# Hybrid layer on eight cores: norm factors multiplied into the split weights, x split as it lands

**Profiler page.** One profiled execution on the slowest core, in us unless ns is written; L12 is line 12 of the kernel. 1 busy time (PEld: TensorE's weight loads), 2 busy tenths in 40 slices (PEclk: granted clock), 3 DMA queues, 4 the chain that ended last, 5 costly groups with the idle time before them and its releaser, 6 DMA issues.

```text
span 449.0 us, 7095 instructions; the slowest of 8 cores (421.6 to 449.0 us)
## 1 busy us (share of the span) xinstructions
PE 410.9 (92%) x2675; PEld 366.8 (82%) x2675; DVE 192.5 (43%) x598; ACT 151.5 (34%) x282; POOL 62.5 (14%) x74
## 2 busy tenths in 40 slices
PE   0798699959999999999999799999999999999993
PEld 0697588738998865778777689999999999999992
DVE  1944427675776877877536722431001000010003
ACT  2634445554554566446225635421001000000000
POOL 2343322201112122122316000000000000000000
PEclk9979999989999999999989999888888888888887
DMA  6878158821301108100019947977777776700001
GB/s 189 260 219 232 65 142 279 240 66 47 95 0 50 47 5 178 20 2 0 4 37 293 334 157 231 316 253 221 217 219 231 218 224 217 234 0 1 1 0 53
DMA packets 23498, 62.82 MB, mean 140 GB/s; under 512 B 4552, under 2 KB 8488, under 8 KB 23464
## 3 DMA queue, kind: packets, MB, share of 16 engines
q1 hardware_dynamic: 21376, 60.21, 44.6%
q10 hardware_dynamic: 2088, 2.16, 1.5%
HBM read 61.11 MB, written 1.24 MB: 139 GB/s over the span
## 4 chain that ended last, share of the span: by engine, by line
PE 40%; issue 40%; DVE 8%; POOL 4%; ACT 4%; DMA 2%; SPq 1%; POOLq 0%; DVEq 0%; ACTq 0%
PE wide L1399 11%; PE wide L1390 6%; PE wide L1391 6%; PE wide L1392 6%; POOL x_gain L833 3%; DMA x_in<-in_x_p 2%; ACT junk L694 2%; PE wide L1668 2%; PE wide L1661 2%; PE wide L1538 1%; PE wide L1555 1%; PE wide L1477 1%; ACT probs_T L765 1%; SPq L533 1%; POOL row_scale_col L823 1%
## 5 line engine op out<-in xcount | busy, mean ns | idle before, releaser
L1390 PE MATMUL wide<-w_hi_lo,x_hi_lo 128*128 128x512 f32 (+3 forms) x216 | 85.5, 396 | 23.8 <-DVE w_hi_lo L918 11.6
L1391 PE MATMUL wide<-w_hi_lo,x_hi_lo 128*128 128x512 f32 (+3 forms) x216 | 82.8, 383 | 0.0
L1392 PE MATMUL wide<-w_hi_lo,x_hi_lo 128*128 128x512 f32 (+3 forms) x216 | 82.3, 381 | 0.0
L1390 PEld LDWEIGHTS wide<-w_hi_lo,x_hi_lo 128*128 128x128 f32 (+1 forms) x216 | 41.3, 191 | 33.6 <-issue 25.0
L1392 PEld LDWEIGHTS wide<-w_hi_lo,x_hi_lo 128*128 128x128 f32 (+1 forms) x216 | 41.0, 190 | 8.7
L1391 PEld LDWEIGHTS wide<-w_hi_lo,x_hi_lo 128*128 128x128 f32 (+1 forms) x216 | 41.2, 191 | 7.5
L694 ACT ACTIVATE junk<-score,key 128x1024 bf16<-128x1024 f32 x32 | 36.7, 1146 | 21.9 <-DVE key L1007 18.1
L1399 PE MATMUL wide<-h_gained,w_raw_x 128*128 128x144 f32 x272 | 41.0, 322 | 0.0
L1399 PEld LDWEIGHTS wide<-h_gained,w_raw_x 128*128 128x128 f32 x272 | 40.4, 222 | 0.0
L1399 PE MATMUL wide<-f,w_raw_mid 128*128 128x144 f32 x224 | 32.8, 318 | 0.0
L1399 PEld LDWEIGHTS wide<-f,w_raw_mid 128*128 128x128 f32 x224 | 32.6, 219 | 0.0
(11 more groups left out here) (264 smaller groups left out, 668.0 us busy)
## 6 DMA issues: line engine op xcount, KB each, us to landing
w_raw_mid<-in_w_blocks SPq DMA_DIRECT2D x30, 512.0 KB, 5.9
w_raw_x<-in_w_blocks SPq DMA_DIRECT2D x27, 512.0 KB, 4.7
w_raw_late<-in_w_blocks SPq DMA_DIRECT2D x15, 512.0 KB, 4.8
w_raw_high<-in_w_blocks SPq DMA_DIRECT2D x10, 512.0 KB, 5.7
w_raw_early<-in_w_blocks SPq DMA_DIRECT2D x10, 512.0 KB, 8.0
x_in<-in_x_p SPq DMA_DIRECT2D x6, 512.0 KB, 6.7
w_raw_low<-in_w_blocks SPq DMA_DIRECT2D x4, 512.0 KB, 9.0
w_key_raw<-in_w_key SPq DMA_DIRECT2D x4, 328.0 KB, 8.3
```

The source lines that it names most:

```text
L1390: nc.tensor.matmul(out, lhs[0], rhs[0], start=first, stop=False)
L1391: nc.tensor.matmul(out, lhs[0], rhs[1], start=False, stop=False)
L1392: return nc.tensor.matmul(out, lhs[1], rhs[0], start=False, stop=last)
```

**Old kernel.**

- time: 453.19 us
- profiled execution: 450.8 us, span 449.0 us (core 1, the slowest; the others 421.6 to 448.4)
- busy: PE 410.9, DVE 192.5, ACT 151.5, POOL 62.5 us
- granted TensorE clock, cores 0 to 7: 0.914 0.912 0.976 0.979 0.978 0.972 0.979 0.975
- transfers: 62.82 MB, mean 140 GB/s

**Task.**

```python
def rms_norm(x, gain):
    y = x * lax.rsqrt(jnp.mean(x * x, axis=-1, keepdims=True) + EPS)
    return y * gain

def hybrid_layer(x, ret_s0, past_k, past_v, past_ki, w_in, w_out, w_up, w_down, ...):
    a = rms_norm(x, g_pre_mix)                        # x: 1024 prompt rows, or 16 per sample
    rq, rk, rv, rg, aq, ak, av, iq, ik, iw = split(a @ w_in)
    o_ret, s_new = retention_mixer(rq, rk, rv, rg, pos, ret_s0, chunk)
    o_att = sparse_attend(aq, iq, iw, pos, k_all, v_all, ki_all, rel_bias, n_sel)  # top-k of index scores
    mix = concatenate([o_ret, o_att]) @ w_out
    h = x + rms_norm(mix, g_post_mix)
    f = square(relu(rms_norm(h, g_pre_ffn) @ w_up)) @ w_down
    return h + rms_norm(f, g_post_ffn), s_new, ak, av, ik
```

**Patch.** ScalarE and VectorE multiply by the factors as they split weights (two operations of 512 columns per block, as each 128-row chunk of the weights has its own factor), and the x tiles are split unmultiplied, straight from where they landed. The blocks of keys and values are laid out by chunk. Only the core's own rows are still multiplied by GpSimd. x has five places; all x tiles are issued ahead of the first weight blocks. Squares, sums and means come one tile later in the order of ScalarE, VectorE and TensorE. VectorE makes the low part of two blocks that GpSimd made, and copies the sample's keys between two sums of the scores.

```diff
-    x_in = place("x_in", [P, 3, DC, P])
-    x_gain = place("x_gain", [P, 2, DC, P])
+    x_in = place("x_in", [P, X_RING, DC, P])          # X_RING = 5
...
-            nc.scalar.activation(part(0, b), raw(b), ACT.Copy).then_inc(w_hi, 1)
+            for i, c in split_chunks(b):
+                op = nc.scalar.activation(part(0, b)[:, i], raw(b)[:, i], ACT.Copy, scale=gains[:, 0, c:c + 1])
+            op.then_inc(w_hi, 1)
...
-            kind.tensor_tensor(part(1, b), raw(b), part(0, b).bitcast(F32),
-                               ALU.subtract).then_inc(w_lo[by_pool(b)], 1)
+            for i, c in split_chunks(b):
+                op = nc.vector.scalar_tensor_tensor(part(1, b)[:, i], raw(b)[:, i], gains[:, 0, c:c + 1],
+                                                    part(0, b)[:, i].bitcast(F32), ALU.mult, ALU.subtract)
+            op.then_inc(w_lo, 1)
...
             def tile_in(k):
-                if 3 <= k < OWN:
-                    sp.wait_ge(x_gained, x_count(k - 3))
-                    sp.wait_ge(x_squared, k - 2)
+                if X_RING <= k < OWN:
+                    sp.wait_ge(x_lo, x_count(k - X_RING))
+                    sp.wait_ge(x_squared, k - X_RING + 1)
...
-            tile_in(1)
-            tile_in(2)
-            for k in range(3, TILES):
-                if k < OWN:
-                    weights_in(k - 3)
+            for k in range(1, TILES):
                 tile_in(k)
+            for b in ISSUED[:4]:
+                weights_in(b)
...
             def rows_hi(k, c):
-                act.wait_ge(x_gained, x_count(k, c.start))
-                nc.scalar.activation(xx[0][:, c, tokens(k)], x_gain_of(k)[:, c], ACT.Copy).then_inc(x_hi, 1)
+                x_arrived(act, k, 0 if k == 0 and c.start == 0 else 1)
+                nc.scalar.activation(xx[0][:, c, tokens(k)], x_raw(k)[:, c], ACT.Copy).then_inc(x_hi, 1)
...
             for k in range(1, TILES):
                 rows_hi(k, slice(0, DC))
-                square(k)
+                square(k - 1)
...
-                if k >= 2:
-                    keep_tile(k - 2)
+                if k >= 3:
+                    keep_tile(k - 3)
...
             for k in range(TILES):
-                rows_gained(k)
-                if k >= 2:
-                    tile_scale(k - 2)
...
-            for b in (KV_FIRST + 2, KV_FIRST + 3):
-                split_lo(pool, nc.gpsimd, b)
+                tile_scale(k)
+                if k in (2, 3):
+                    rows_gained(OWN + k - 2)
...
             for k in range(1, TILES):
                 rows_lo(k, slice(0, DC))
-                row_sums(k)
-                if k >= 2:
-                    row_mean(k - 2)
+                row_sums(k - 1)
+                if k >= 3:
+                    row_mean(k - 3)
...
-                if m < 2:
-                    split_lo(dve, nc.vector, KV_FIRST + m)
+                if m < 3:
+                    split_lo(dve, KV_FIRST + m)
...
+                if j == 7:
+                    split_lo(dve, KV_FIRST + 3)
+                if j == 13:
+                    dve.wait_ge(ak_turned, 3)
+                    nc.vector.tensor_copy(kS[:, PAST:LS], ak_place(SAMPLE)).then_inc(k_new, 1)
...
-            dve.wait_ge(ak_turned, 3)
-            nc.vector.tensor_copy(kS[:, PAST:LS], ak_place(SAMPLE)).then_inc(k_new, 1)
...
             def rows_by(out, b, t):
-                for i in range(4):
-                    wait_low(pe, b + i)
                 for c in range(DC):
+                    if c % 2 == 0:
+                        wait_low(pe, b + c // 2)
+                    cols = slice(512 * (c % 2), 512 * (c % 2 + 1))
-                    mm = three(out, [v[:, c, tokens(t)] for v in xx],
-                               [v[:, ring_slot(b):ring_slot(b) + 4, P * c:P * (c + 1)] for v in w], c == 0, c == DC - 1)
+                    mm = three(out, [v[:, c, tokens(t)] for v in xx], [v[:, ring_slot(b) + c // 2, cols] for v in w],
+                               c == 0, c == DC - 1)
...
             def key_tile(t):
...
                     three(out, [v[:, c, tokens(t)] for v in xx], [v[:, c] for v in w_key], c == 0, c == DC - 1)
+                    if t and c == DC // 2:
+                        tile_sum(t - 1)
+
+            def tile_sum(t):
+                n = rows_of(t)
                 pe.wait_ge(x_summed, 3 * t + 3)
...
+            tile_sum(SAMPLE)
+
+            pe.wait_ge(x_gained, 2)
             index_query(0)
```

More of the change, by code:

```diff
@@ L47 @@
 RAW = RAW_MID + RAW_X + RAW_LATE
-LANDINGS = 8
+LANDINGS, X_RING = 8, 5
 KEY_COLS = 3 * P - HD + HEADS
@@ L90, in landing @@
     return n % LANDINGS, n // LANDINGS + 1
[L93 to L101, removed]
 def split_plan():
@@ L382, in raw @@
             return w_x[:, n - RAW_MID] if n < RAW_MID + RAW_X else w_late[:, n - RAW_MID - RAW_X]
-        w_hi, w_lo = sem("w_hi_done"), {False: sem("w_lo_by_dve"), True: sem("w_lo_by_pool")}
-        x_landed, x_last = [sem(f"x_landed{i}") for i in range(3)], [sem("x_own_landed"), sem("x_sample_landed")]
+        w_hi, w_lo = sem("w_hi_done"), sem("w_lo_done")
+        x_landed, x_last = [sem(f"x_landed{i}") for i in range(X_RING)], [sem("x_own_landed"), sem("x_sample_landed")]
         x_first = sem("x_first_landed")
@@ L422, in layer_kernel @@
             sem(f"at_{n}") for n in ("turned", "kept", "pv", "rb", "rb_kept", "mixed"))
-        s_qk, s_lg, s_exp, s_rd, s_dg, s_turned, s_kept, s_pv, s_rb, s_mixed = (
-            sem(f"as_{n}") for n in ("qk", "logits", "exp", "rden", "diag", "turned", "kept", "pv", "rb_kept", "mixed"))
+        s_qk, s_lg, s_exp, s_rd, s_dg, s_turned, s_kept, s_pv, s_rb = (
+            sem(f"as_{n}") for n in ("qk", "logits", "exp", "rden", "diag", "turned", "kept", "pv", "rb_kept"))
         m_done, m_sq, m_scaled, h_done = (sem(f"out_{n}") for n in ("proj", "sq", "scaled", "h"))
@@ L438, in x_raw @@
         def x_raw(k):
-            return x_in[:, k % 3] if k < OWN else xo[:, :, 0:P] if k == OWN else xo[:, :, P:MINE]
-        def x_gain_of(k):
-            return x_gain[:, k % 2] if k < OWN else xg_own[:, :, 0:P] if k == OWN else xg_own[:, :, P:MINE]
+            return x_in[:, k % X_RING] if k < OWN else xo[:, :, 0:P] if k == OWN else xo[:, :, P:MINE]
         def x_arrived(eng, k, half=1):
@@ L449, in x_arrived @@
             elif k < OWN:
-                eng.wait_ge(x_landed[k % 3], 16 * (k // 3 + 1))
+                eng.wait_ge(x_landed[k % X_RING], 16 * (k // X_RING + 1))
             else:
@@ L482, in wait_low @@
         def wait_low(eng, b):
-            eng.wait_ge(w_lo[by_pool(b)], lows_before(b) + 1)
+            eng.wait_ge(w_lo, split_index(b) + 1)
         def raw_landed(eng, b):
@@ L490, in part, with split_chunks @@
             return w[i][:, ring_slot(b)]
+        def split_chunks(b):
+            first = 2 * (split_index(b) % 4)
+            return [(slice(512 * i, 512 * (i + 1)), first + i) for i in range(2)]
         def split_hi(act, b):
@@ L501, in split_hi, with split_lo @@
                 wait_low(act, KV_FIRST + 3)
-            nc.scalar.activation(part(0, b), raw(b), ACT.Copy).then_inc(w_hi, 1)
-        def split_lo(eng, kind, b):
-            eng.wait_ge(w_hi, split_index(b) + 1)
-            kind.tensor_tensor(part(1, b), raw(b), part(0, b).bitcast(F32),
-                               ALU.subtract).then_inc(w_lo[by_pool(b)], 1)
+            for i, c in split_chunks(b):
+                op = nc.scalar.activation(part(0, b)[:, i], raw(b)[:, i], ACT.Copy, scale=gains[:, 0, c:c + 1])
+            op.then_inc(w_hi, 1)
+        def split_lo(dve, b):
+            dve.wait_ge(w_hi, split_index(b) + 1)
+            for i, c in split_chunks(b):
+                op = nc.vector.scalar_tensor_tensor(part(1, b)[:, i], raw(b)[:, i], gains[:, 0, c:c + 1],
+                                                    part(0, b)[:, i].bitcast(F32), ALU.mult, ALU.subtract)
+            op.then_inc(w_lo, 1)
         key_part = lambda i: slice(DC // KEY_PARTS * i, DC // KEY_PARTS * (i + 1))
@@ L535, in tile_in @@
             def tile_in(k):
-                if 3 <= k < OWN:
-                    sp.wait_ge(x_gained, x_count(k - 3))
-                    sp.wait_ge(x_squared, k - 2)
-                done = x_landed[k % 3] if k < OWN else x_last[k - OWN]
+                if X_RING <= k < OWN:
+                    sp.wait_ge(x_lo, x_count(k - X_RING))
+                    sp.wait_ge(x_squared, k - X_RING + 1)
+                done = x_landed[k % X_RING] if k < OWN else x_last[k - OWN]
                 sp.dma_start(x_raw(k), a["x_s"] if k == SAMPLE else a["x_p"][k]).then_inc(done, 16)
@@ L601, in keys_weights_hi @@
                 act.wait_ge(w_key_in[i], 16)
-                nc.scalar.activation(w_key[0][:, key_part(i)], w_key_raw[:, key_part(i)], ACT.Copy).then_inc(w_key_hi, 1)
+                for c in range(DC)[key_part(i)]:
+                    op = nc.scalar.activation(w_key[0][:, c], w_key_raw[:, c], ACT.Copy, scale=gains[:, 0, c:c + 1])
```

(55 more changed lines are left out.)

**Predicted.** The prediction took TensorE, in the first 63 us, to be bound by what feeds it. From 453.2 us it took 15 for the x tiles and 0.5 for the earlier copy, giving 437.7, stated as 438, range 432.5 to 444.

**Effect.** Faster: a run takes 3.2% less time than it did.

The changed kernel takes 438.19 us (median) where the kernel before takes 453.16 in the same comparison; the ratio is 0.968, 95% interval 0.965 to 0.971, so it is faster; the medians differ by 15.0 us, and the ratio stands for 14.6. The profiled execution of the changed kernel has a span of 434.7 us on its slowest core (before 449.0).

What follows compares the result with a forecast made beforehand.

Steps and rivals of the forecast that it cites:

- Tile 1 starts 3.9 us earlier: Start of the x tiles: tile 1's matmuls start near 17.3 us instead of 21.16, needing only rounding and subtraction after landing.
- The later tiles follow at TensorE's pace, as VectorE and ScalarE need only 2.8 us a tile each: Tiles 1 to 7: without TensorE's idle parts six tiles take 24.8 us, 9.3 us less than before.
- At full clock six tiles take 21 us: Tiles 1 to 7: with 24 matmuls 0.14 us apart, 13 us less than before.
- The earlier copy brings 0.5 us net, as the selection lasts as long as the units: Before the keys-and-values units: TensorE may start up to 4.4 us sooner, but selection and two more VectorE splits leave 0.5.
- Denser loads cost a microsecond or two: Transfers before the units: 18 MB in 78 instead of 95 us, 240 GB/s; a loss of 1 or 2 us possible.
- Slower, by late weights and the selection: Scores and last stages: late weights eat the 15 us, later selection costs 1.5, low clock begins earlier: 456 us; slower 0.03.
- The total of 438: Whole kernel: forecast time 438 us, from a sum of 437.7; faster by over 2% given 0.87.

**Why the prediction's total was right, and two of its terms were not.**

The main cause of the gain (453.16 to 438.19 us, ratio 0.968 with 0.965 to 0.971, which stands for 14.6 us) is that GpSimd's multiplication of x by the norm factors no longer stands between the landing of a tile and its split. The kernel before with nothing but that multiplication taken out, three places for x and the old order kept, has a ratio of 0.978 (0.976 to 0.980), and its x tiles are done 9.5 us earlier; with the whole change it is 10.8 us. The second cause is the copy of the sample's keys between two sums: put back alone, it costs 3.3 us at the start of the keys-and-values units and brings the ratio from 0.968 to 0.975. Together these are 12.8 of 14.1 us at the start of the units (96.4 us before, 82.3 after, medians of eight cores).

- **Tile 1 starts 3.9 us earlier.** Held. From its landing to its first matmul it was 6.2 us and is 2.4 (core 1 before, core 7 after); in the median of the eight cores the first matmul starts at 16.7 us instead of 20.9, 4.2 earlier. Two parts made it up: the multiplication of 2.06 us, and VectorE's two adds of squares, which stood in front of the subtraction and took 4.42 us beside two multiplications on GpSimd; they take 1.14 us alone and stand behind it now. The Trainium skill (page "SBUF — State Buffer", section "SBUF: two separate sides") calls the port pair of VectorE and GpSimd "an exclusive lock, not a bandwidth split" for a VectorE operation with two inputs from SBUF beside a GpSimd one that reads it; the trace agrees, as on core 1 the adds ended at 19.64 us, right behind GpSimd's multiplications (19.35).
- **The later tiles follow at TensorE's pace, as VectorE and ScalarE need only 2.8 us a tile each.** This step failed. Each needs about that much, but they work in series: mean, power on GpSimd, kept keys, the next rounding behind them in ScalarE's order, subtraction, adds, and the next mean. That ring is 5.05 us long. Before, it was 6.29, with the multiplication, behind the power in GpSimd's order, in the place of the kept keys (2.44 us from power to rounding, now 1.19). TensorE has 3.95 us of work. So what lies between the first matmul of tile 1 and the first index query became 6.5 us shorter (42.9 to 36.4), where the prediction took 11, and the x tiles brought 10.8 us and not 15. With each mean moved ahead of the adds of squares the tiles are 3.95 us apart, the stage is 3.5 us shorter still, and the ratio goes to 0.959 (0.956 to 0.962): these are the microseconds that the sum had counted and the change did not bring.
- **At full clock six tiles take 21 us.** This upper end of the range, 13 us for the later tiles instead of 9.3, was out of reach. Its matmuls are 0.14 us apart; in the trace at full clock they are 0.15 apart, the matmuls that sum the squares and turn the keys come on top, and in the kernel with each mean moved ahead of the adds, where TensorE has no wait left, tiles 1 to 6 took 24.4 us. Nor was there time to win back from the low clock. Before, TensorE was busy 0.43 of the 3 us from 18 to 21 us, and in the 6 us behind that its granted clock was 0.50, the lower of its two levels (1.2 GHz): 22 matmuls, where the changed kernel did 45 at 1.00. That is about 3 us of TensorE's time (at the changed kernel's rate 22 matmuls take 2.9 us), but the ring of the other engines went on at 6.29 us from its first mean (25.25 us) and TensorE was waiting for it again by 42.98 us. No run had the clock alone changed; this is read from the trace.
- **The earlier copy brings 0.5 us net, as the selection lasts as long as the units.** This step failed too. The copy brought 3.3 us of idle and the kernel kept them all (ratio 0.975 with the copy put back against 0.968). Over the four kernels that were tried on one chip, 8.1 us between the starts of their units were 8.2 us between their times. The selection was close to its limit but not at it: before, the prompt rows' mask was ready 4.5 us ahead of its first reader (221.2 and 225.7 us on core 3), and VectorE, which uses it next, was waiting for TensorE. I had read a chain with 44 serial steps beside the units as a bound without looking at how long its result then lay unused.
- **Denser loads cost a microsecond or two.** Not seen: the stretch between the x tiles and the units is no longer than before (29.2 us against 32.5 in the median, and the difference is the copy's 3.3).
- **Slower, by late weights and the selection.** It did not come.

The total of 438 held by luck, because the two misses cancel in the main: 4.2 us too much for the tiles, about 3 too little for the copy. At the start of the units the change had brought 14.1 us, where the sum had 15.5; the medians of the times differ by 15.0, and where the rest comes from was not looked for. The five places, the loads ahead and the two splits taken from GpSimd were not tried apart. The multiplication and the copy leave 1.3 us for them, and the kernel with the multiplication alone taken out lost 1.0 us (median) where the own rows' multiplication met a subtraction, so there is little for them to explain. That squares, sums and means come one tile later in the order made no difference (with them back in the old order the ratio is 0.967, 0.965 to 0.969).

**What to carry to other kernels.**

When no engine is busy and the stages still repeat at a fixed period, follow one tile round until you are back at the same operation of the next tile, through each engine's own order of instructions as well as through the waits: the sum of that ring is the period, and the busy time of each engine is not. A factor that can be put into the operand that is split once per kernel, instead of the one that is split for every tile, leaves the ring. And before a long serial chain is called a bound, look at how long its result lies before it is used. The same holds for an engine that works slowly for a while: what it loses counts only if the others then wait for it.

**What the runs showed of the hardware.**

A VectorE subtraction that takes 1.22 us took 2.43 when a multiplication of 1.90 us on GpSimd had begun 0.54 us ahead of it; it ended at 36.40 us, 1.07 us behind the multiplication's end at 35.33, as if it had stood until then. In a ring without slack one such meeting shifts all that follows by 1.2 us. In the kernel with each mean moved ahead of the adds the same multiplication (1.89 us) met an add that takes 0.29 us alone. The add took 1.91 us, and TensorE had no wait, as its own work sets the pace there.

In the kernel before, TensorE idled for about 3 us before tile 1 and lost about 3 more at a granted clock of 0.50 behind it. Neither held up the rest: VectorE, ScalarE and GpSimd went on at their own pace, and TensorE had caught up before the next tile was ready for it.
